# Sample attention over paged keys: unnormalised keys turned, scores scaled afterwards, work of two pairs interleaved

### Which function is being tuned?

```python
def rmsnorm(x, g):
    xf = x.astype(jnp.float32)
    y = xf * lax.rsqrt(jnp.mean(xf * xf, axis=-1, keepdims=True) + EPS)
    return y.astype(x.dtype) * g
...
def nsa_mix(h, past_cmp, past_sel, win_buf, q_start, w_in, w_out, qn_g, kn_g, pe, w1, w2, table):
...
    q = rmsnorm(parts[0].reshape(B, T, C_HEADS, HEAD_DIM), qn_g)
...
    kc = rmsnorm(compress(cmp_full[:, :, 0], pe[0], w1[0], w2[0]), kn_g)
    vc = compress(cmp_full[:, :, 1], pe[1], w1[1], w2[1])
    o_cmp, p_cmp = cmp_attend(q, kc, vc, q_pos, table)
    idx, valid = select_blocks(p_cmp, q_pos, kc.shape[1], nsb)
...
    kb = to_blocks(rmsnorm(sel_full[:, :, 0], kn_g))
    vb = to_blocks(sel_full[:, :, 1])
    o_sel = selected_branch(q, kb, vb, idx, valid, q_pos, table)
...
        ctx = jnp.concatenate([win_buf, win_rows], axis=1)
        o_win = window_attend(q[:, None], rmsnorm(ctx[:, :, 0], kn_g)[:, None], ctx[:, :, 1][:, None],
                              q_pos[None], k_pos, table)[:, 0]
...
    o = gates[:, :, 0] * o_cmp + gates[:, :, 1] * o_sel + gates[:, :, 2] * o_win
    return o.reshape(B, T, C_HEADS * HEAD_DIM) @ w_out, cmp_rows, sel_rows, new_win
```

### What was edited?

Keys are transposed as they are loaded and scored as they are. Their squares are taken in place after the transposes. Roots of a pair's 96 sums are transposed once, and small products with 0/1 matrices (`spread`) lay them out as the scores lie; VectorE multiplies the scores by them before the biases. The compressed branch of all four pairs is done at the start. The gates and the softmax's sums are applied to the output and not to the weights; the three branches' outputs lie side by side in PSUM. Keys and values of a page come in one transfer. Two buffer sets alternate between pairs: the first sequence of a pair goes by SyncE's queue, the second by GpSimd's. A pair's set is loaded when the pair two before has finished its values, and keys of the next pair are transposed and scored within the steps of this one. The buffers take the room of the split weights, so the first two units of the output projection are loaded near the end of the sample attention and split after it. The old loops over pairs, which stand above, are replaced in full.

```diff
-kr = [sb(f"kr{i}", [P, 12, 256], where=f_spot) for i in range(2)]
+kvp = [[sb("kvp00", [P, 8, 2, 256], where=f_spot), sb("kvp01", [P, 8, 2, 256], where=[raw_at + 2 * 8192])], [None, None]]
+kvw = [[sb("kvw00", [P, 4, 2, 256], where=f_spot), sb("kvw01", [P, 4, 2, 256], where=[raw_at + 4 * 8192])], [None, None]]
+rawX = [sb(f"rawX{s}", [P, KD * UW], where=[x_spot[0] + 8192 * s]) for s in range(2)]
 v_spot = [f_spot[0]]
-vr = [sb(f"vr{i}", [P, 12, 256], where=f_spot) for i in range(2)]
+kvp[1] = [sb("kvp10", [P, 8, 2, 256], where=f_spot), sb("kvp11", [P, 8, 2, 256], where=[raw_at])]
+kvw[1] = [sb("kvw10", [P, 4, 2, 256], where=f_spot), sb("kvw11", [P, 4, 2, 256], where=[raw_at + 5 * 8192])]
...
+def sequence(eng, b):
+    cache = a["cache_sel_kv"]
+    i, b2 = b // 2 % 2, b % 2
+    for j in range(8):
+        page = eng.value_load(ptab[0:1, 8 * b + j:8 * b + j + 1], min_val=0, max_val=cache.shape[0] - 1)
+        eng.dma_start(kvp[i][b2][:, j], cache[bass.ds(page, 1), :, 0].rearrange("i p v g d -> (i p) v (g d)")
+                      ).then_inc(kv_landed[i][j // 4] if b2 == 0 else kv_pooled[i], 16)
+    eng.dma_start(kvw[i][b2][:, :, :, :], a["state_win_kv"][0, b].rearrange("(n p) v g d -> p n v (g d)", p=P)
...
-        with sp.Fori(0, 4) as i:
...
+        sequence(sp, 0)
+        sp.wait_ge(o_placed, 8)
+        sequence(sp, 2)
+        sp.wait_ge(s_pv, 1)
+        sequence(sp, 4)
+        sp.wait_ge(s_pv, 3)
+        sequence(sp, 6)
+        sp.wait_ge(s_pv, 5)
+        for u in range(2):
+            sp.dma_start(rawX[u][:, :].rearrange("p (k n) -> p k n", n=UW), w_out[:, :, u * UW:(u + 1) * UW]).then_inc(raw_landed[u], 16)
+        sp.wait_ge(s_pv, 7)
         for u in range(2, 4):
...
+        sequence(pool, 1)
         pool.wait_ge(o_placed, 8)
...
+        sequence(pool, 3)
+        pool.wait_ge(s_pv, 1)
+        sequence(pool, 5)
+        pool.wait_ge(s_pv, 3)
+        sequence(pool, 7)
...
+        def take_keys(i, c):
+            for j in range(4):
+                m = turn_slot("keys", i, 4 * c + j)
+                act.wait_ge(s_turned, m + 1)
+                if j == 0 and 3 * i + c >= 2:
+                    act.wait_ge(s_scored, 3 * i + c - 1)
+                nc.scalar.activation(KT[(3 * i + c) % 2][:, j, :], ps[:, 4 + m % 2, :], ACT.Copy).then_inc(s_taken, 1)
...
+        def square_keys(i, c):
             for b2 in range(2):
...
+                act.wait_ge(s_turned, turn_slot("keys", i, 4 * c + 2 * b2 + 1) + 1)
+                k = (kvp[i % 2][b2][:, 4 * c:4 * c + 4] if c < 2 else kvw[i % 2][b2][:, 0:4])[:, :, 0, :]
+                nc.scalar.activation(k, k, ACT.Square).then_inc(s_sq, 1)
+        def roots(i):
+            act.wait_ge(s_var, 2 * i + 1)
+            nc.scalar.activation(kss3[:, 1, :], kss3[:, 0, :], ACT.Sqrt).then_inc(s_root, 1)
+            nc.scalar.preload_act_table(ACT.Exp)
+            m = turn_slot("roots", i)
+            act.wait_ge(s_turned, m + 1)
+            nc.scalar.activation(rT[:, :], ps[0:96, 4 + m % 2, 0:P], ACT.Copy).then_inc(s_taken, 1)
+        def keep_scores(i):
+            act.wait_ge(s_scored, 3 * i + 2)
+            if i > 0:
+                act.wait_ge(s_turned, turn_slot("weights", i - 1, 3) + 1)
+            nc.scalar.activation(S[:, 0:PAST], ps[:, 0:2, :].rearrange("p b n -> p (b n)"), ACT.Copy).then_inc(s_kept, 1)
...
+        def split_out(u):
+            act.wait_ge(raw_landed[u], OUT1 * 8 + 16)
+            nc.scalar.activation(wH[u][:, :], rawX[u][:, :], ACT.Copy).then_inc(hi_done, 1)
...
+        roots(0)
+        for i in range(4):
+            if i < 3:
+                take_keys(i + 1, 0)
+                exps_of(i, 0)
+                square_keys(i + 1, 0)
+                take_weights(i, 0)
+                take_keys(i + 1, 1)
+                exps_of(i, 1)
+                square_keys(i + 1, 1)
+                for k in range(1, 4):
+                    take_weights(i, k)
+                take_keys(i + 1, 2)
+                square_keys(i + 1, 2)
+                keep_scores(i + 1)
+                roots(i + 1)
+            else:
+                exps_of(i, 0)
+                take_weights(i, 0)
+                exps_of(i, 1)
+                for k in range(1, 4):
+                    take_weights(i, k)
+        for u in range(2):
+            split_out(u)
+        act.wait_ge(s_o, 8)
...
+        def reduce_squares(i, c):
+            for b2 in range(2):
+                dve.wait_ge(s_sq, 6 * i + 2 * c + b2 + 1)
+                k = (kvp[i % 2][b2][:, 4 * c:4 * c + 4] if c < 2 else kvw[i % 2][b2][:, 0:4])[:, :, 0, :]
+                ins = nc.vector.tensor_reduce(kss3[:, 0, :].rearrange("p (n b g) -> p n b g", n=12, b=2)[:, 4 * c:4 * c + 4, b2, :],
+                                              k.rearrange("p n (g d) -> p n g d", d=HD), AX.X, ALU.add)
+            return mark(ins)
+        def variance(i, summed):
+            dve.wait_ge(own, summed)
+            nc.vector.tensor_scalar(kss3[:, 0, :], kss3[:, 0, :], 1.0 / HD, EPS, ALU.mult, ALU.add).then_inc(s_var, 1)
+        def invert_roots(i):
+            dve.wait_ge(s_root, i + 2)
+            if i > 0:
+                dve.wait_ge(s_turned, turn_slot("roots", i - 1) + 1)
+            nc.vector.reciprocal(kss3[:, 2, :], kss3[:, 1, :]).then_inc(s_var, 1)
+        def normalise(i, c):
+            c0, k = (0, 512, 1056)[c], MULT[c]
+            dve.wait_ge(s_spread, 3 * i + k + 1)
+            if c < 2:
+                dve.wait_ge(s_kept, i + 1)
+            nc.vector.tensor_tensor(S[:, c0:c0 + 512], S[:, c0:c0 + 512], ps[:, 7 - k % 2, :], ALU.mult).then_inc(s_mult, 1)
+        def new_keys(i, br):
+            c0 = (PAST, 1568)[br]
+            return mark(nc.vector.tensor_tensor(S[:, c0:c0 + NS], ps[:, 3, 256 + 64 * i + NS * br:256 + 64 * i + NS * br + NS],
+                                                bnew[:, i, :], ALU.add))
+        def softmax(i):
+            if i > 0:
+                dve.wait_ge(s_turned, turn_slot("weights", i - 1, 3) + 1)
+            dve.wait_ge(s_scored, 3 * i + 3)
+            kept = mark(nc.vector.tensor_copy(S[:, 1056:1568], ps[:, 2, :]))
+            new_keys(i, 0)
+            new_keys(i, 1)
+            dve.wait_ge(own, kept)
+            normalise(i, 2)
+            dve.wait_ge(s_mult, 3 * i + 1)
+            biased_ = mark(nc.vector.tensor_tensor(S[:, 1056:1568], S[:, 1056:1568], biasw[:, :], ALU.add))
+            normalise(i, 0)
+            dve.wait_ge(own, biased_)
+            found = mark(nc.vector.tensor_reduce(smallS[:, 8:9], S[:, 1056:1600], AX.X, ALU.max))
+            normalise(i, 1)
+            dve.wait_ge(own, found)
+            nc.vector.tensor_scalar(smallS[:, 4:5], smallS[:, 8:9], -1.0, None, ALU.mult).then_inc(s_max, 1)
+            dve.wait_ge(s_mult, 3 * i + 3)
+            link(nc.vector.tensor_tensor(S[:, 0:PAST], S[:, 0:PAST], bias[:, 0:PAST], ALU.add))
             dropped = S[:, 64:960].rearrange("p (j k) -> p j k", k=64)
...
+            mask = E4[:, 2, 14 * i:14 * i + 14].rearrange("p (j n) -> p j n", n=1).to_broadcast([P, 14, 64])
+            dve.wait_ge(s_cmp, 3)
+            link(nc.vector.tensor_tensor(dropped, dropped, mask, ALU.add))
+            link(nc.vector.tensor_reduce(smallS[:, 7:8], S[:, 0:1056], AX.X, ALU.max))
+            nc.vector.tensor_scalar(smallS[:, 3:4], smallS[:, 7:8], -1.0, None, ALU.mult).then_inc(s_max, 1)
+        def factors(i):
+            dve.wait_ge(s_exp, 2 * i + 2)
+            link(nc.vector.reciprocal(smallS[:, 9:11], smallS[:, 5:7]))
+            return mark(nc.vector.tensor_tensor(gh[:, i, 1:3, :], gh[:, i, 1:3, :],
+                                                smallS[:, 9:11].rearrange("p (b n) -> p b n", n=1).to_broadcast([P, 2, 2]), ALU.mult))
+        def gather(i, ready):
+            f = gh[:, i, :, :].rearrange("p b (h n) -> p (b h) n", n=1).to_broadcast([P, 6, HD])
+            dve.wait_ge(own, ready)
+            dve.wait_ge(s_pv, 2 * i + 1)
+            link(nc.vector.tensor_tensor(W6[:, :, :], ps[:, 6, 0:384].rearrange("p (k d) -> p k d", d=HD), f, ALU.mult))
+            nc.vector.tensor_reduce(O[:, :], W6[:, :, :].rearrange("p k d -> p d k"), AX.X, ALU.add).then_inc(s_o, 1)
...
+        def lower_out(u):
+            dve.wait_ge(hi_done, OUT1 + u + 1)
+            dve.wait_ge(s_pv, 5 + 2 * u)
+            nc.vector.tensor_tensor(wL[u][:, :], rawX[u][:, :], wH[u][:, :].bitcast(F32), ALU.subtract).then_inc(lo_done, 1)
+        compressed_branch()
+        variance(0, reduce_squares(0, 2))
+        invert_roots(0)
+        for i in range(4):
+            softmax(i)
+            if i < 3:
+                reduce_squares(i + 1, 0)
+            ready = factors(i)
+            if i < 3:
+                reduce_squares(i + 1, 1)
+                variance(i + 1, reduce_squares(i + 1, 2))
+            gather(i, ready)
+            if i < 3:
+                invert_roots(i + 1)
+            place_output(i)
+        for u in range(2):
+            lower_out(u)
...
```

(136 more changed lines are left out.)

302 lines of the change are left out of this document (138 added, 164 removed).

### What did one profiled run look like?

One profiled execution on the slowest core, in us unless ns is written; L12 is line 12 of the kernel. 1 busy time (PEld: TensorE's weight loads), 2 busy tenths in 40 slices (PEclk: granted clock), 3 DMA queues, 4 the chain that ended last, 5 costly groups with the idle time before them and its releaser, 6 DMA issues.

```text
span 1851.7 us, 31841 instructions
## 1 busy us (share of the span) xinstructions
PE 1619.2 (87%) x11834; PEld 1452.5 (78%) x11834; DVE 852.8 (46%) x1226; ACT 699.6 (38%) x856; POOL 150.4 (8%) x262
## 2 busy tenths in 40 slices
PE   4699999896799999699998898999884566699997
PEld 1499988795799998599998897888773344699996
DVE  0344433676444443444443432443375565444442
ACT  1433333332333333333332344665454443333332
POOL 6000000622020000000000001222100000000000
PEclk9899999898899999799999698999797666899998
DMA  9676688341366778567645443344404444234543
GB/s 256 210 241 225 198 261 259 100 152 44 114 196 205 228 231 267 182 211 228 212 143 182 125 148 92 98 116 164 181 1 127 128 140 127 91 113 159 161 152 98
DMA packets 278097, 304.05 MB, mean 164 GB/s; under 512 B 9929, under 2 KB 270129, under 8 KB 277896
## 3 DMA queue, kind: packets, MB, share of 16 engines
q1 hardware_dynamic: 273744, 287.55, 49.5%
q0 software_dynamic: 4288, 15.60, 2.5%
HBM read 299.92 MB, written 11.92 MB: 168 GB/s over the span
## 4 chain that ended last, share of the span: by engine, by line
PE 75%; DVE 11%; DMA 5%; ACT 4%; issue 3%; SPq 0%; DVEq 0%; POOL 0%; ACTq 0%; POOLq 0%
PE ps L1618 18%; PE ps L1620 17%; PE ps L1619 17%; PE ps L1843 7%; PE ps L1641 4%; DMA ada<-in_ada_w_dram 2%; DMA raw<-in_ffn_w_dram 2%; PE ps L2012 2%; PE ps L1827 2%; DVE wL L1066 2%; DVE smallS L1477 1%; ACT wH L702 1%; PE ps L1997 1%; PE ps L1940 1%; PE ps L2108 1%
## 5 line engine op out<-in xcount | busy, mean ns | idle before, releaser
L1618 PE MATMUL ps<-hH,wL 128*128 128x288 f32 x1824 | 557.9, 306 | 37.3 <-DVE hL L1123 22.2
L1066 DVE TENSOR_TENSOR wL<-raw,wH 128x2048 fp32r<-128x2048 f32 (+2 forms) x178 | 369.7, 2077 | 449.0 <-ACT wH L702 449.0
L702 ACT ACTIVATE wH<-raw 128x2048 fp32r<-128x2048 f32 (+2 forms) x178 | 309.9, 1741 | 642.3 <-PE ps L1620 535.1
L1619 PE MATMUL ps<-hL,wH 128*128 128x288 f32 x1824 | 545.9, 299 | 0.0
L1620 PE MATMUL ps<-hH,wH 128*128 128x288 f32 x1824 | 544.1, 298 | 0.0
L1618 PEld LDWEIGHTS ps<-hH,wL 128*128 128x128 f32 x1824 | 348.6, 191 | 60.1 <-issue 39.2
L1620 PEld LDWEIGHTS ps<-hH,wH 128*128 128x128 f32 x1824 | 350.8, 192 | 0.0
L1619 PEld LDWEIGHTS ps<-hL,wH 128*128 128x128 f32 x1824 | 350.5, 192 | 0.2
L1618 PE MATMUL ps<-hidH,wL 128*128 128x288 f32 x704 | 212.2, 301 | 6.3 <-DVE wL L1066 6.2
L1619 PE MATMUL ps<-hidL,wH 128*128 128x288 f32 x704 | 207.6, 295 | 0.0
L1620 PE MATMUL ps<-hidH,wH 128*128 128x288 f32 x704 | 207.4, 295 | 0.0
(11 more groups left out here) (352 smaller groups left out, 1684.8 us busy)
## 6 DMA issues: line engine op xcount, KB each, us to landing
raw<-in_ffn_w_dram SPq DMA_DIRECT2D x88, 1024.0 KB, 5.1
ada<-in_ada_w_dram SPq DMA_DIRECT2D x72, 1024.0 KB, 5.2
raw<-in_ffn_w_dram SPq DMA_DIRECT2D x32, 768.0 KB, 4.7
raw<-in_ffn_w_dram SPq DMA_DIRECT2D x32, 640.0 KB, 5.6
craw<-in_cache_cmp_kv_dram SPq DMA_DIRECT2D x64, 256.0 KB, 3.5
raw<-in_nsa_w_in_dram SPq DMA_DIRECT2D x10, 1024.0 KB, 5.3
raw<-in_even_w_in_dram SPq DMA_DIRECT2D x8, 1024.0 KB, 5.5
kr<-in_cache_sel_kv_dram SPq DMA_DIRECT2D x64, 128.0 KB, 2.2
```

The lines of the kernel that those rows point to most:

```text
L702: nc.scalar.activation(wH[parity][:, 0:k * UW], raw[parity][:, 0:k * UW], ACT.Copy).then_inc(hi_done, 1)
L1066: nc.vector.tensor_tensor(wL[parity][:, 0:k * UW], raw[parity][:, 0:k * UW], wH[parity][:, 0:k * UW].bitcast(F32), ALU.subtract).then_inc( ...
L1618: nc.tensor.matmul(o, l_, rhsH, start=first, stop=False)
L1619: nc.tensor.matmul(o, h, rhsL, start=False, stop=False)
```

### How long did it take before?

| what | value |
| --- | --- |
| median of the runs | 1856.25 us |
| profiled execution, its own time | 1853.55 us |
| its span | 1851.7 us |
| PE busy | 1619.2 us, 87% |
| DVE / ACT / POOL busy | 46% / 38% / 8% |
| mean granted TensorE clock | 0.915 |
| 1250 to 1300 us (before the sample attention) | PE busy 49.94 of 50.00, clock 0.96 |
| 1404 to 1448 us (sample attention) | PE busy 26.62 of 44.00, clock 0.73 |
| 1448 to 1490 us | PE busy 26.20 of 42.00, clock 0.66 |
| 1490 to 1532 us | PE busy 26.15 of 42.00, clock 0.63 |
| 1532 to 1575 us | PE busy 27.30 of 43.00, clock 0.68 |

### What was predicted before the run?

The prediction took loading to bind the sample attention's middle pairs; its terms, 27 + 20 + 2 x 41.5 + 30 + 6, gave 166 us against 181.7, 16 us less, hence 1840 us for the kernel, range 1818 to 1858.

### Faster or slower?

The edit saved 1.3% of the run time.

The change takes 1832.82 us (median of 4 runs, 1827.87 to 1837.51), the kernel before 1857.47 us beside it (1856.25 to 1861.48): ratio 0.9873, 95% interval 0.9848 to 0.9897, a gain of 24.6 us by the medians. The profiled execution took 1837.51 us against 1853.55.

What follows compares the result with a forecast made beforehand.

Steps and rivals of the forecast that it cites:

- The load of a set: Middle pairs of the sample attention: loading 6.3 MB binds, 22 us with issue and landing, so pairs cost about 42 us again.
- 309 GB/s: Loading of a pair's keys and values: the best rate seen in the stretch before, giving 20 us for 6.3 MB.
- the turning needs the whole GpSimd half: Start of a pair: turning its keys must wait until GpSimd's whole half of the set has landed.
- The copies and squares beside the softmax: Each pair: 7.2 us of key copies and 2 x 2.76 us of squares run beside the previous pair's softmax.
- The scaling removed from VectorE: Each pair: the change removes the scaling of the keys, 2 x 3.36 us of DVE.
- The terms of the sum: Sample attention: 27, 20, 2 x 41.5, 30 and 6 us make 166 us, against 181.7 before; 16 us less.
- First pair: Start of the sample attention: 27 us until the second pair has landed, then 20 to the end of the first values.
- The wait named for it: In the first pair's term: waiting until the second pair's set has landed, 27 us.
- Middle pairs: Second and third pair of the sample attention: 2 x 41.5 us.
- Last pair: Fourth pair of the sample attention: 30 us, as its keys no longer wait.
- Tail: End of the sample attention: 6 us for the gather and the two lowered weight units, until now split beforehand.
- The other side: Loading at only 150 to 200 GB/s: 32 us or more a set, three 10 us waits, 1870 us; slower given 0.12.

Runs made afterwards that it cites:

- new serial chain: The change with all key work of the next pair (turning, copies, squares, scores) put after this pair's values: 1832.34 us, ratio 0.9858 to the kernel before.
- the wait split: The change with a pair's first keys waiting for the first four pages of each sequence only, the next keys for the rest: 1822.23 us, ratio 0.9805.

### Why was the prediction right, and why its reason was not?

The forecast was 1840 us, in a range of 1818 to 1858, and 16 us less in the sample attention. The kernel took 1832.8 us against 1857.5, and the trace shows the stretch from the end of the prompt's attention to the output projection shrink from 186.7 to 170.3 us, by 16.4.

**The main cause.** The interleaving was not it. The normalisation of the keys costs 9.9 us less of the stretch in the new layout than in the old one. Keys are now turned before the sums of their squares are known, so the sums no longer stand ahead of the next pair's copies, and the scores are scaled in place of the keys. Leaving normalisation out shortened the stretch by 44.2 us in the old layout (with later loads left out too, so that nothing hid it) and by 34.3 us in the new layout with the next pair's keys placed after this pair's values, a kernel as fast as the change (1832.3 us). The loads left out don't explain the difference: before, ScalarE waited for keys only twice, 4.3 us in all, and both times the squares were done (1488.9, 1533.7) before VectorE came to sum them (1490.0, 1534.3). The difference of 9.9 us is more than half of the 17.5 us between these two layouts with normalisation (186.7 and 169.2); by the medians it is 44.0 against 32.4 us. It sits in the pairs after the first: 130.1 us fall to 100.2 before, 10 us a pair, and 113.0 to 93.3 now, 6.6 a pair. The first pair loses 14 us in both. What normalisation costs within the interleaved kernel itself was not measured. Before, the chain shows the order of the steps like this (start us, us, what):

```profile
1490.00 3.37 DVE smallS L1477
...
1493.39 0.20 DVE smallS L1478
...
1493.61 0.04 ACT smallS L954
...
1494.10 0.61 ACT KT L963
1494.75 3.79 PE ps L1997 x16
```

ScalarE may not copy the first sequence's turned keys (L963) until the second sequence's sum (L1477) has come, because the root stands before the copies in its program. In the new serial chain the sum comes after the copies, and TensorE scores the last third of the keys meanwhile, before it too stands still (`kss` holds the sums and roots, L999 squares, L1595 sums, L2194 lays the roots out as the scores lie):

```profile
1486.15 0.52 ACT KT L992
...
1487.13 1.06 ACT kvw L999
1488.21 2.36 DVE kss L1595 x2
...
1492.02 0.75 DVE kss L1609
...
1493.74 3.33 PE ps L2194 x14
```

TensorE's waits in this stage, before and in the new serial kernel (what it waited for: us in total, times, longest):

```profile
PE ps L1997 <- ACT KT L963: 15.4, 12, 3.7
...
PE ps L2177 <- DVE kss L1609: 18.4, 4, 4.7
```

So TensorE stands up to 3.7 us before the held copies there, and up to 4.7 us before the inverse roots here. Normalisation still costs 6.6 us a pair, and which step holds the 3.4 us a pair that were saved is not shown: the runs size normalisation as a whole, with its squares (2.76 us among the copies of the weights before, on the chain), sums, roots and scaling together.

The other 7.6 us (142.5 against 134.9 without normalisation) are the rest of the layout, net of a tail that is 4 us longer. No run took these parts one by one: outputs gathered beside other work, the compressed branch done once, weights not scaled, both sequences issued side by side. TensorE's granted clock moved as well: its mean in the stretch was 0.67 before, 0.72 in the new serial kernel and 0.74 in the change, and 0.82 and 0.78 in the old and new layouts without normalisation. How much of each difference is the clock, no run separates.

**The load of a set, forecast to bind the middle pairs.** Right. It was put at 22 us, 20 of them for 6.3 MB at 309 GB/s, and took 19.8, with 383 GB/s in its second half; from landed keys to the end of the values 19.5 us were counted and 18.9 measured (1466.0 to 1484.8). Pairs came 38.8 and 40.7 us apart, against 41.5 forecast. Without the later loads the kernel took 1824.3 us. With all loads it took 1822.2 us, 10.6 less than the change, when the first keys waited for four pages of each sequence only. So "the turning needs the whole GpSimd half" was the right condition, and it is all that the load costs: the rate is enough.

**The copies and squares beside the softmax, forecast as the gain.** Wrong. With all of the next pair's key work put behind this pair's values the kernel took 1832.3 us, the same. Interleaving shortens the last pair (28.6 us instead of 38.9), but it asks for a pair's load before the softmax of the pair ahead and not after its values, so that the middle pairs wait (38.8 and 40.7 us against 36.8 and 37.2), and it delays the first pair's end: 51.6 us into the stretch instead of 45.5. With the wait split, the interleaved layout is 10.4 us of stretch ahead of the serial one (158.8 against 169.2), and 6.2 ahead of the serial one that takes a sequence at a time (165.0).

**The scaling removed from VectorE, 6.7 us a pair.** Its busy time was no measure of its worth. A product of the same size put back, behind the turning, cost 5.3 us in all; the two middle pairs together, which wait for their load, took 1 us less and not more.

**The terms of the sum.** First pair: 47 us to the end of the values forecast, 51.6 measured. The wait named for it was the wrong one: the second pair's set landed after 21 us (the transfers ended by 1415.6) and not 27, and nothing waited for it. What held TensorE were the first pair's roots, which it turned 26 us into the stretch (1420.4) after standing 4.7 us for them; then softmax and values took 25 us and not 20. Middle pairs: 83 against 79.4. Last pair: 30 against 28.6. Tail: 6, and some 4 us of copying and splitting outputs that the sum counted on neither side; 10.7 measured, with 4.5 us for the two `wL` units ahead of `hL`. The sum comes to 170 us, as forecast, because these errors cancel; that is luck, and so is it that the gain was met though its reason, the interleaving, brought nothing.

**The other side.** The strongest way to a slower kernel was a set that loads at the 150 to 200 GB/s of most slices before and takes 32 us. Each load took 20 us. Those slices did not show what the transfer engines could move: the pages went in pieces of 128 KB, one issued about every 1.1 us, which is some 120 GB/s (an estimate from these two numbers). The change issues pieces of 256 KB from two engines. The 309 GB/s had come from a slice of window values and weight units; that they served as the rate of the pages was luck too.

**What stays open.** The medians say 24.6 us and the two traces 16.4 for the stretch, with the rest of the kernel equal in them (1665.0 and 1665.5 us). The profiled run of before (1853.55) was faster than the four runs beside the change, that of the change the slowest of its four (1837.51), so the two traces show 16.0 us for the whole kernel, less than the medians do. In eleven traces of kernels that share that rest it takes 1662 to 1672 us, so a trace can differ by that much elsewhere. Whether the remaining 8 us come from the change or from these runs isn't settled.

### What carries over to other kernels?

When two stages are interleaved, ask what each now needs earlier, and which wait grants it: here a prefetch whose buffer comes free late met a need that came early, and the overlap was worth nothing until the wait asked only for the part that was used (170.3 us of stretch against 169.2 without interleaving, then 158.8). A scale factor that must be summed first is best applied after the work that doesn't need it, and judged by what it holds up in program order, not by its busy time. To size one part of a chain, leave it out in both layouts, and see that no new bound (here the issuing of transfers) hides the answer.

### What did the runs show of the hardware that was not expected?

- Two queues with 2 KB rows moved 383 GB/s over 10 us at a transfer share of 1.01 with one core of the chip in use. In the kernel before, one queue with 1 KB rows (window values and weight units, 1552.5 to 1559.5 us) moved 352 GB/s over 7 us at a share of 1.07. The Trainium skill, "DMA: Bandwidth & Descriptors", section "Where 436 GB/s comes from", puts the limit of such loads from HBM at about 358 GB/s for a core; the measurement is above it, between that and the page's 435.
- Issuing a page whose number is read from a table costs 1.0 to 1.2 us on SyncE and 1.15 us on GpSimd, whatever its size, 128 or 256 KB. With 128 KB pieces the 32 pages and four window transfers of a pair took 39.7 us to issue, and that became the bound when normalisation went.
- Products for different blocks of 32 rows of the output overlap: 96 score products of 0.707 us each kept PE busy for 15.1 us in the change, where in pairs of blocks 96 of 0.750 us took 28.9 us before. The Trainium skill, "TensorEngine Tiling (Array Packing)", section "Tiling Modes", says that tiles work independently; the trace agrees. It didn't decide the time here: with the next pair's keys behind this pair's values, the kernel took 1827.7 us with one sequence at a time, two blocks, and 1832.3 with four. Groups of instructions, in the change and then before (busy us, mean ns of one):

```profile
L2171 PE MATMUL ps<-KT,QB 128*32 128x512 f32 x96 | 15.1, 707 | 4.8 <-ACT KT L992 4.8
```

```profile
L2012 PE MATMUL ps<-KT,QS 128*32 128x512 f32 x96 | 28.9, 750 | 5.3 <-ACT KT L963 5.3
```
